# Low weight splits on GpSimd in pieces of 256 columns outside the feed-forward blocks

### What is the reference?

```python
for i in range(2):
    h = h + 0.5 * swiglu(rms_norm(h, g[0]), ffn_w_in[i, 0], ffn_w_out[i, 0])
    hn = rms_norm(h, g[1])
    h = h + (rwkv7_time_mix(hn, ...) if i == 0 else dsa_attention(hn, ...))
    h = h + 0.5 * swiglu(rms_norm(h, g[2]), ffn_w_in[i, 1], ffn_w_out[i, 1])
x = h[:, 16:]
# second block
proj = rms_norm(x) @ w_in                    # q, k, v of half a; latents of half b
mixed = concat([dilated_attention(qa, ka, va), causal_block_attention(qb, kb, vb)])
h = x + mixed @ w_o
h = h + square(relu(rms_norm(h) @ w_ff1)) @ w_ff2

def rwkv7_time_mix(h, mix, ...):
    xx = shift(h) - h
    xr, xw, xk, xv, xa, xg = h + xx * mix    # six mixed inputs
    r, k, v = xr @ w_r, xk @ w_k, xv @ w_v   # and low-rank paths for w, a, g
    ...                                      # recurrence over the tokens, group norm
    return ((yn + bonus) * g) @ w_o
```

### What was edited?

Outside the stages whose names begin with f (the feed-forward blocks of the first block) or contain _ff (that of the second), GpSimd's subtraction of one part of a unit is issued in pieces of 256 columns: four instructions for a part of 1024, two for one of 512. The count that TensorE and the loads wait for rises once, with the last piece. The waits ahead are the same and come once for each part.

```diff
-                            nc.gpsimd.tensor_tensor(wlo[U % SPL][:, part], raw[U % RAW][:, part],
-                                                    whi[U % SPL][:, part].bitcast(F32), ALU.subtract
-                                                    ).then_inc(s_lo, 1)
+                            step_ = part.stop - part.start if name[0] == "f" or "_ff" in name else 256
+                            for at in range(part.start, part.stop, step_):
+                                piece = slice(at, min(at + step_, part.stop))
+                                last = nc.gpsimd.tensor_tensor(wlo[U % SPL][:, piece], raw[U % RAW][:, piece],
+                                                               whi[U % SPL][:, piece].bitcast(F32), ALU.subtract)
+                            last.then_inc(s_lo, 1)
```

### What does the profiler show before the change?

One profiled execution on the slowest core, in us unless ns is written; L12 is line 12 of the kernel. 1 busy time (PEld: TensorE's weight loads), 2 busy tenths in 40 slices (PEclk: granted clock), 3 DMA queues, 4 the chain that ended last, 5 costly groups with the idle time before them and its releaser, 6 DMA issues.

```text
span 1679.2 us, 40683 instructions
## 1 busy us (share of the span) xinstructions
PE 1591.4 (95%) x16236; PEld 1513.8 (90%) x16236; DVE 731.6 (44%) x1549; ACT 758.7 (45%) x1271; POOL 1078.7 (64%) x548
## 2 busy tenths in 40 slices
PE   6999989799998999999999989999999999889998
PEld 6999989688877999999999987699999987689998
DVE  4332169774546333223332288656331445453300
ACT  5444446832323444444444433554455534445532
POOL 5777846563405777777778763077888853248895
PEclk9999999899899999999999999999999999899999
DMA  6444523310012444454445531064545532225551
GB/s 242 176 176 138 191 88 129 123 64 3 3 53 90 162 175 159 156 204 159 176 151 171 205 130 49 2 236 155 194 145 210 190 125 80 76 76 181 192 204 75
DMA packets 37908, 231.32 MB, mean 138 GB/s; under 512 B 4527, under 2 KB 6680, under 8 KB 16552
## 3 DMA queue, kind: packets, MB, share of 16 engines
q1 hardware_dynamic: 36552, 228.57, 38.4%
q10 hardware_dynamic: 1248, 1.24, 0.2%
HBM read 228.67 MB, written 2.63 MB: 138 GB/s over the span
## 4 chain that ended last, share of the span: by engine, by line
PE 83%; DVE 9%; issue 3%; ACT 2%; POOL 1%; DMA 1%; SPq 0%; DVEq 0%; ACTq 0%; POOLq 0%
PE PS L767 68%; PE PS L766 2%; DVE PS L1929 1%; POOL wlo L721 1%; DVE xl L1699 1%; PE PS L988 1%; PE PS L995 1%; DMA raw<-w_f_in_in 1%; ACT whi L2489 1%; DVE ktmp L1973 1%; PE PS L1003 1%; DVE score L2145 1%; PE PS L1365 1%; PE PS L1153 0%; PE PS L1027 0%
## 5 line engine op out<-in xcount | busy, mean ns | idle before, releaser
L721 POOL TENSOR_TENSOR wlo<-raw,whi 128x1024 fp32r<-128x1024 f32 x472 | 1032.1, 2208 | 541.0 <-ACT whi L2489 485.5
L767 PE MATMUL PS<-xh,whi 128*128 128x272 f32 (+1 forms) x2336 | 682.1, 292 | 33.8 <-POOL wlo L721 21.6
L767 PE MATMUL PS<-xl,whi 128*128 128x272 f32 (+1 forms) x2336 | 673.8, 288 | 0.0
L767 PE MATMUL PS<-xh,wlo 128*128 128x272 f32 (+1 forms) x2336 | 673.2, 288 | 0.0
L2489 ACT ACTIVATE whi<-raw 128x1024 fp32r<-128x1024 f32 x472 | 449.0, 982 | 261.5 <-PE PS L767 226.4
L767 PEld LDWEIGHTS PS<-xh,whi 128*128 128x128 f32 x2336 | 446.2, 191 | 43.6 <-issue 25.7
L767 PEld LDWEIGHTS PS<-xl,whi 128*128 128x128 f32 x2336 | 447.7, 192 | 0.4
L767 PEld LDWEIGHTS PS<-xh,wlo 128*128 128x128 f32 x2336 | 447.7, 192 | 0.0
L767 PE MATMUL PS<-hid_h,whi 128*128 128x272 f32 (+1 forms) x960 | 274.4, 286 | 4.2 <-POOL wlo L721 4.2
L767 PE MATMUL PS<-hid_h,wlo 128*128 128x272 f32 (+1 forms) x960 | 274.1, 285 | 0.0
L767 PE MATMUL PS<-hid_l,whi 128*128 128x272 f32 (+1 forms) x960 | 273.1, 285 | 0.0
(11 more groups left out here) (381 smaller groups left out, 1654.7 us busy)
## 6 DMA issues: line engine op xcount, KB each, us to landing
raw<-w_f_in_in SPq DMA_DIRECT2D x88, 1024.0 KB, 4.8
raw<-w_f_dn_in SPq DMA_DIRECT2D x64, 704.0 KB, 4.0
raw<-w_b_ff_in SPq DMA_DIRECT2D x32, 1024.0 KB, 4.7
raw<-w_rk_k_in SPq DMA_DIRECT2D x4, 1024.0 KB, 4.8
raw<-w_rk_r_in SPq DMA_DIRECT2D x4, 1024.0 KB, 5.0
raw<-w_rk_v_in SPq DMA_DIRECT2D x4, 1024.0 KB, 4.8
raw<-w_rk_o_in SPq DMA_DIRECT2D x4, 1024.0 KB, 4.9
raw<-w_at_q_in SPq DMA_DIRECT2D x4, 1024.0 KB, 5.1
```

The lines of the kernel that those rows point to most:

```text
L721: nc.gpsimd.tensor_tensor(wlo[U % SPL][:, part], raw[U % RAW][:, part], whi[U % SPL][:, part].bitcast(F32), ALU.subtract).then_inc(s_lo, 1)
L767: mm(out, a, b, start=start and n == 0, stop=stop and n == 2, **kw)
```

### How long did it take before?

| what | value |
|---|---|
| time, median of 3 | 1681.71 us (1679.60 to 1682.82) |
| profiled execution, its own time | 1681.0 us |
| span of the profile | 1679.2 us |
| granted TensorE clock, mean | 0.972 of full speed |
| PE busy | 1591.4 us (95%) |
| POOL (GpSimd) busy | 1078.7 us (64%) |
| ACT (ScalarE) busy | 758.7 us (45%) |
| DVE (VectorE) busy | 731.6 us (44%) |
| chain that ended last | PE 83%, DVE 9%, issue 3%, ACT 2%, POOL 1% |

### What was expected?

TensorE was taken to set the feed-forward pace and to wait for VectorE in both mixers and the second block's attention. Gains of 13 us (1 us for each of four groups, 3, 4, 2) less 6 us gave 1675 us, range 1662 to 1686.

### What happened to the run time?

Run time went down by 1.1%.

The changed kernel takes 1660.06 us (median of 4, 1658.78 to 1664.77) against 1680.65 us for the kernel before in the same comparison; the ratio is 0.9887, 95% interval 0.9869 to 0.9904. That is 20.6 us less. Its profiled execution took 1659.63 us, with a span of 1657.8 us.

The account below looks back on a forecast made before the run.

Parts of the forecast that it names:

- The mechanism: Mixers and second block's attention: VectorE waits until GpSimd's running instruction ends; a lone wait of up to 2.2 us falls under 0.8 us.
- The price of a contended instruction: Where GpSimd works without a break, VectorE and GpSimd alternate: four L1929 take 4 x (0.5 + 0.75) = 5.0 us.
- four such groups: Groups of four L1929, the first mixer's mixed inputs: 1 us gained for each of four groups.
- where it had 3 us: The eight L1973 (`ktmp`, ahead of the recurrence), 11.84 us on the chain: 3 us gained.
- the 4 us priced for the rotary products: Four rotary products, 9.5 us on the chain that ended last: 4 us gained.
- what was priced for the scores of these stages: Part of one joint gain of 2 us over hn, score and the rest.
- 6 us of loss: GpSimd's added fixed time and later stage starts, over some 45 units, most in stretches with slack: 6 us lost.
- The 0.75 to 0.82 us taken for a piece: GpSimd's time for a 256-column piece, from 2427 ns for 1024 and 1353 ns for 512 columns; four take 3.0 to 3.3 us.
- The strongest way to the other side: VectorE's waits keep their sum, GpSimd limits the projections; 0.4 us lost on half the units gives 1690 us; chance of slower 0.18.
- the predicted 7 us: Whole kernel: net gain of 7 us, from 13 us of gains against 6 us of loss.
- the 6 us or so priced for the attentions: Gains of 4 us over the rotary products and 2 us over hn, score and the rest.

### Why was the prediction right in its direction and wrong in its size?

**The measured outcome and its main cause.** The kernel went from 1680.65 us to 1660.06 us, 20.6 us less; 1675 us (1662 to 1686 us) was predicted, about 7 us less. The main cause is that VectorE's instructions with two operands in SBUF wait for the GpSimd split that is running, and that a split of 256 columns ends sooner than one of 1024. In the first mixer these waits stood on the chain that ended last. The shorter waits are worth about 10 us by themselves; the other half of the gain goes with less time at TensorE's half clock. With GpSimd's splits all but left out ahead of the recurrence none of the 56 VectorE instructions looked at took over 510 ns; with pieces of 256, 512 and 1024 columns the longest of the eight `ktmp` instructions (a product made there) took 987, 1540 and 2656 ns. With pieces in the first mixer alone the kernel took 1661.76 us against 1682.23 us, nearly all of the gain; with pieces in the attentions alone 1677.57 us against 1679.24 us, a ratio of 0.9988 whose interval (0.9964 to 1.0012) holds 1.

The Trainium skill, page "SBUF — State Buffer", section "Who interferes with whom", says that a VectorE instruction with two SBUF inputs contends with a GpSimd instruction that reads SBUF. The trace agrees for `ktmp`: in the kernel before its eight instructions took 2.6 us where they met a split (four) and 0.49 us where they did not (four).

**The mechanism** of the prediction, VectorE let in at the end of the shorter GpSimd instruction that is running, was right in the first mixer. It was wrong for two instructions in the attentions, which waited for the end of a whole row of pieces.

**The price of a contended instruction was too high.** The prediction took 0.5 us of VectorE and 0.75 us of GpSimd in turn, so 5.0 us for four of the first mixer's mixed inputs, "hardly less than now", and priced 1 us for each of four such groups all the same; one of these four took only 3.5 us before. In the trace the eight `ktmp` instructions and GpSimd's pieces run in step at 0.90 us (7.20 us for eight), 0.3 us less than a piece's 0.70 us and VectorE's 0.49 us one after the other. Four mixed inputs in a row took 3.7 us at such a place. The mixed inputs with what stands between them took 61.5 us from the first to the last, 68.9 us before: 7.3 us less, where the prediction had 4 us; for `ktmp` 4.6 us, where it had 3 us.

**The last input ahead of the first mixer's output projection (rk_o) was not in the sum.** Two of the eight low parts of that input took 2.6 us each, waiting for whole splits; the eight took 7.24 us on the chain before and 4.00 us after. The stretch at rk_o fell from 42.1 us to 37.3 us: 3.2 us by this, and the rest with the granted clock, 0.96 before and 1.00 after.

**The attentions did not give the 4 us priced for the rotary products.** The four rotary products of the index queries did shrink, from 9.4 us (9.5 us in the prediction) to 4.0 us together. But one instruction, the first product for the keys `kiT` of the sparse attention, now took 6.97 us in place of 2.52 us, and another, for the keys `krot` of the second block, 9.92 us in place of 0.42 us. With pieces of 512 columns they took 0.61 us and 0.42 us. From the end of rk_o on, pieces of 256 columns gave nothing at an equal time at half clock, and pieces of 512 columns 5.6 us in the one execution traced. So what was priced for the scores of these stages was not to be seen either.

**GpSimd did not become the limit.** The prediction took 6.0 to 6.5 us of GpSimd for a unit, against TensorE's 5.84 us, and 6 us of loss. Pieces without contention start every 0.70 us (30 of them in 20.87 us), so a unit takes 5.6 us and still hides behind TensorE. At two starts of a stage, ahead of the recurrence and of the sparse attention, GpSimd's pieces now stand on the chain with 2.4 us each, where they did not before. The 0.75 to 0.82 us taken for a piece came from means over splits with and without contention (2427 and 1353 ns), and charged too much for each added instruction. The strongest way to the other side, 0.4 us lost on half of the units, was not seen. That the gain at an equal time at half clock, about 10 us, came near the predicted 7 us is luck: the 6 us or so priced for the attentions were not there, and neither were the 6 us of loss.

**The granted clock was left out of the sum.** This is the largest miss and the step that put the time outside the range: the prediction counted a pause of TensorE at its own length and the clock's answer to it at nothing. About half of the gain, 10 us of 21 us, goes with less time at TensorE's half clock (1.2 GHz in place of 2.4 GHz): 70 us in an execution of the changed kernel, 93 us in one before. The price, 0.45 us for each us at half clock, is the slope over 26 executions of the kernel before. Ahead of the recurrence it goes with the shorter pauses: the traces have 24 us at half clock there before and with pieces in the attentions alone, and 10 to 17 us in all six traced executions of kernels whose waits are shorter there. At rk_o the eight low parts' 7.24 us pause of the chain was followed by a stretch at half clock of 3.4 us, the 4.00 us pause by none. The prediction had such pauses in its rows and priced only the pauses.

**What stays open.** In later stages whose instructions the change doesn't touch, half clock also became less: with pieces in the first mixer only, the last stretch, from the fourth feed-forward block to the fifth, took 375.1 us against 380.9 us, at 0.97 against 0.96. The clock accounts for the time: from the end of rk_o on, seven of the eight traced executions (all but that with pieces of 512 columns) follow their time at half clock to within 0.4 us, at 0.39 us each. Why there was less of it isn't told apart: it may follow from the earlier change or from when these stages happen to run. The same holds for the 3.0 us in the recurrence, which took 103.1 to 107.8 us in three executions with the same pieces ahead of it and at rk_o, as its clock went. The clock's share of the whole gain is an estimate from a line through executions that spread by about 2 us around it. No run held the clock fixed: that the change itself brings the lesser half clock rests on where it fell in the traces and on its return in a second comparison.

### What carries over to other kernels?

Where GpSimd works beside VectorE in SBUF, compare the least and the largest time of one VectorE line: a difference about as long as GpSimd's instruction (2.2 us here, beside splits of 2.4 us) points to such a wait, and it is a cost only where VectorE stands on the chain. Shorten GpSimd's instructions there and price the piece from its rate where it runs alone, and look for single VectorE instructions that now wait through a whole row of pieces: splits cut in halves (512 columns) did as well here as splits cut in quarters (256). Before crediting or doubting a gain of one per cent, note the granted clock of every execution: the same kernel moved by 12 us with it. And when a pause of TensorE is priced, look in the trace whether a stretch at half clock follows it, and price that too.

### What was not expected of the hardware?

A VectorE instruction can wait through many GpSimd instructions in a row, not only the one that runs. `krot` with 128 x 256 elements, in the changed kernel (start, us, engine, line):

```profile
1331.01 9.92 DVE L2326 TENSOR_TENSOR krot<-kg,cs_b 128x256 f32<-128x256 f32 x1
1340.96 0.42 DVE L2327 TENSOR_TENSOR krot<-krot,PS 128x256 f32<-128x256 f32 x1
...
1319.78 20.87 POOL L724 TENSOR_TENSOR wlo<-raw,whi 128x256 fp32r<-128x256 f32 x30
```

GpSimd ran 30 pieces without a break, and `krot` ended when the row did (1340.93 and 1340.65 us). `kiT` ended with a row of 21 pieces in the same way (954.72 and 954.43 us). `ktmp` was let in after every piece. The three executions traced with these pieces in the attentions show `krot` at 9.92, 9.92 and 9.99 us and `kiT` at 6.97, 6.97 and 7.00 us, so it repeats. Why these two and not `ktmp` no run tells. It is not the kind of operation alone: two of the low parts ahead of rk_o, TENSOR_TENSOR like `krot`, met a row of pieces as well and took 0.98 us and 0.96 us. With pieces of 512 columns neither long wait happened.

The Trainium skill, page "SBUF — State Buffer", section "SBUF: two separate sides", describes the shared ports as a lock that whichever engine's instruction starts first gets "for the whole instruction". The single waits here are of that length; the two long waits last for ten GpSimd instructions and more, and for them the measurement decides.

The time of one and the same kernel followed its time at half clock: 1674 us with 80 us of it, 1686 us with 104 us.
